# Expert down weights fetched one place later in the queue, and the last stage's first two weight units sent by GpSimd

### Which function is being tuned?

```python
def hierarchical_moe(hn, w_router_group, w_router_expert, w_gate, w_up, w_down):
    ...
    out = jnp.zeros((b * s, d), jnp.float32)
    for e in range(N_EXPERTS):                       # 32 experts, inner width 256
        hid = jax.nn.silu(t @ w_gate[e]) * (t @ w_up[e])
        out = out + (hid @ w_down[e]).astype(jnp.float32) * comb[:, e:e + 1]
    return out.astype(hn.dtype).reshape(b, s, d)

def second_block(...):
    ...
        h = h + jnp.concatenate([att_out, rnn_out], axis=-1) @ w_out[i]
        hn = rms_norm(h, ffn_norm[i])
        h = h + hierarchical_moe(hn, ...)
        gate = jax.nn.sigmoid(rms_norm(h, ple_norm[i]) @ w_ple_gate[i])   # 2048 x 2048
        h = h + gate * (p[i] @ w_ple_up[i])                               # 256 x 2048
```

### What does the change do?

The down weights of pair 0 are sent between the last output units (as soon as the attention is done with their place) and no longer after the routing is known. In the loop, the down weights of the next pair stand behind the next pair's gate-up, where before those of the current pair stood ahead of it; the wait is on the same event. At the end of the loop this sends the down weights of pair 0 once more. The first two ple units leave SyncE's queue: GpSimd sends them as one transfer, once both half-0 pieces of the extra pair 0 have landed, and TensorE waits for both before the first product. `WUP` now waits until the extra down weights have landed. Some small tiles move to make room, and a small tile of row numbers and the input `p` are sent a little later.

```diff
@@ -91,7 +91,7 @@
         lo, hi = (2048 * s, 2048 * (s + 1)) if half else (UNIT * s, UNIT * (s + 1))
         there = [j for j in range(i) if places[j][0] < SLOTS
                  and (places[j][0] == s or places[j][1] < hi and lo < places[j][2])]
-        signals[s] += 16
+        signals[s] += 0 if key in (("ple", 0), ("ple", 1)) else 16
         places.append((s, lo, hi))
         landed.append(signals[s])
         earlier.append(there[-1] if there else None)
@@ -490,7 +490,7 @@
         YS = big[:, 8256:10304]
         SELP = big[:, 8256:8256 + T2 * PACKED].rearrange("p (t s) -> p t s", t=2)
         SELQ = big[:, 8256 + T2 * PACKED:8256 + (T2 + 1) * PACKED]
-        places_iota = big[:, 18944:18944 + PACKED]
+        places_iota = rowc[:, 16:16 + PACKED]
         PICK = big[:, 10304:10368].rearrange("p (t e) -> p t e", t=2)
         RANK = big[:, 10368:10436].rearrange("p (t e) -> p t e", t=2)
         CW = big[:, 10436:10504].rearrange("p (t e) -> p t e", t=2)
@@ -529,7 +529,7 @@
         dots = small[:, 32:64]
         acts = small[:, 64:80]
         wts = small[:, 80:96]
-        RL = big[:, 14880:14960].rearrange("p (t e) -> p t e", t=2)
+        RL = [big[:, 14880:14920], big[:, 11048:11088]]
         final_rstd = small[:, 28:30]
         ML = small[:, 112:176].rearrange("p (t e) -> p t e", t=2)
         TOPV = small[:, 176:208].rearrange("p (t g e) -> p t g e", t=2, g=2)
@@ -823,8 +823,10 @@
             sp.wait_ge(dotted, PICKS)
             sp.wait_ge(added, len(BY_PE))
             sp.wait_ge(added_dve, len(BY_DVE))
-            sp.dma_start(places_iota, consts[:, CONST_W:CONST_W + PACKED]).then_inc(iota_loaded, 16)
-            for i in range(INDEX["in2", 1, 1, 0], UG):
+            for i in range(INDEX["in2", 1, 1, 0], UG - 2):
+                if i == INDEX["in2", 1, 9, 0]:
+                    sp.wait_ge(qk_ready, 4)
+                    sp.dma_start(places_iota, consts[:, CONST_W:CONST_W + PACKED]).then_inc(iota_loaded, 16)
                 load(i)
             gate_up = experts[:, 0:2, :, :].rearrange("e h p n -> h p e n")
             down = experts[:, 2:3, :, :].rearrange("e h p n -> p (e h) n")
@@ -836,12 +838,18 @@
 
             def load_down(e, expert):
 
-                sp.dma_start(WD[:, e:e + 1, :, :].rearrange("p e f n -> p e (f n)"), down[:, expert, :]).then_inc(dn_loaded[e], 16)
-
+                sp.dma_start(WD[:, e:e + 1, :, :].rearrange("p e f n -> p e (f n)"), down[:, expert, :]).then_inc(dn_loaded, 16)
+
+            sp.wait_ge(attended, 8)
+            sp.wait_ge(route_in, 1)
+            for e in range(2):
+                load_down(e, slice(e, e + 1))
+                load(UG - 2 + e)
             for half in range(2):
                 for e in range(2):
                     sp.wait_ge(w_used, UG - 3 + 2 * half + e)
                     load_half(half, e, slice(e, e + 1))
+            sp.wait_ge(squares, 16)
             sp.dma_start(PIN, A["p_2"][0, 0].rearrange("(t p) n -> p t n", p=P)).then_inc(lru_pin_loaded, 16)
 
             sp.wait_ge(rounds_ready, 1)
@@ -851,25 +859,25 @@
             with sp.Fori(0, n_rounds) as r:
                 with sp.Fori(0, PAIRS // 2 - 1) as i:
                     for p in range(2):
-                        sp.wait_ge(dn_used, r * PAIRS + i * 2 + (p + 1))
-                        for e in range(2):
-                            load_down(e, ds(i * 4 + (2 * p + e), 1))
                         for half in range(2):
                             sp.wait_ge(gu_used, r * (2 * PAIRS) + i * 4 + (2 * p + half + 5))
                             for e in range(2):
                                 load_half(half, e, ds(i * 4 + (2 * p + 2 + e), 1))
+                        sp.wait_ge(dn_used, r * PAIRS + i * 2 + (p + 2))
+                        for e in range(2):
+                            load_down(e, ds(i * 4 + (2 * p + 2 + e), 1))
                 for pair in (PAIRS - 2, PAIRS - 1):
-                    sp.wait_ge(dn_used, r * PAIRS + (pair + 1))
-                    for e in range(2):
-                        load_down(e, slice(2 * pair + e, 2 * pair + e + 1))
+                    nxt = (pair + 1) % PAIRS
                     for half in range(2):
                         sp.wait_ge(gu_used, r * (2 * PAIRS) + (2 * pair + half + 5))
                         for e in range(2):
-                            nxt = 2 * ((pair + 1) % PAIRS) + e
-                            load_half(half, e, slice(nxt, nxt + 1))
-            for j in range(8):
+                            load_half(half, e, slice(2 * nxt + e, 2 * nxt + e + 1))
+                    sp.wait_ge(dn_used, r * PAIRS + (pair + 2))
+                    for e in range(2):
+                        load_down(e, slice(2 * nxt + e, 2 * nxt + e + 1))
+            for j in range(2, 8):
                 if j == 2:
-                    sp.wait_ge(dn_used, n_rounds * PAIRS + 1)
+                    sp.wait_ge(dn_loaded, n_rounds * (32 * PAIRS) + 32)
                     sp.dma_start(WUP, A["w_ple_up_2"][0].rearrange("(k p) n -> p k n", p=P)).then_inc(ple_loaded, 16)
                 if j < SLOTS:
                     sp.wait_ge(gu_loaded[SLOT[UG + j]], n_rounds * (16 * PAIRS) + 16)
@@ -952,6 +960,11 @@
                                 to = e * CAP + t * CAPT
                                 last = pool.tensor_copy(XTE[:, p, 7:16, to:to + CAPT], XPB[:, t, :, ds(at[e][t], CAPT)])
                         last.then_inc(window_ready, 1)
+            for e in range(2):
+                pool.wait_ge(gu_loaded[half_slot(0, e)], n_rounds * (16 * PAIRS) + 16)
+            pool.sem_inc(windows, 1)
+            first = WHOLE.index(ORDER[UG])
+            pool.dma_start(W[:, 0:2, :], units_of_8[first:first + 2].rearrange("u p n -> p u n")).then_inc(gate_loaded, 16)
 
 
         @block.tensor
@@ -1669,8 +1682,7 @@
                         scatter(3, 1 - p, y + 1, added_at + 6)
 
                         pe.wait_ge(selt_kept, r * PAIRS + i * 2 + (p + 1))
-                        for e in range(2):
-                            pe.wait_ge(dn_loaded[e], r * (16 * PAIRS) + i * 32 + 16 * (p + 1))
+                        pe.wait_ge(dn_loaded, r * (32 * PAIRS) + i * 64 + 32 * (p + 1))
                         for n in range(4):
                             for f in range(2):
                                 for e in range(2):
@@ -1716,7 +1728,10 @@
                     pe.wait_ge(set_free, 2 * SETS + 2 * (n - 1))
                 for j in range(2):
                     u = UG + 2 * n + j
-                    pe.wait_ge(w_loaded[SLOT[u]], LANDED[u])
+                    if n == 0:
+                        pe.wait_ge(gate_loaded, 16)
+                    else:
+                        pe.wait_ge(w_loaded[SLOT[u]], LANDED[u])
                     for t in range(T2):
                         for k in range(8):
                             if n == 0 and t == 0:
...
```

More of the change, by code:

```diff
@@ L603, in two_blocks @@
         gu_loaded = [sem(f"gu_loaded{s}") for s in range(SLOTS)]
-        dn_loaded = [sem(f"dn_loaded{e}") for e in range(2)]
+        dn_loaded, gate_loaded = sem("dn_loaded"), sem("gate_loaded")
         gu_used, dn_used = sem("gu_used"), sem("dn_used")
@@ L2097, in _ @@
                         t, c = what
-                        square_parts(out2_added, 4 * t + c + 1, t, c, XC.rearrange("p b s -> p (b s)")[:, 0:CH], squares)
+                        to = XC.rearrange("p b s -> p (b s)")[:, 0:CH] if t == 0 else big[:, 5632:5632 + CH]
+                        square_parts(out2_added, 4 * t + c + 1, t, c, to, squares)
                         if t == 1 and c == 2:
@@ L2570, in logits @@
                 dve.wait_ge(routed, t + 1)
-                TS(RL[:, t, 0:4], ps[:, 0:4], rstd[:, t:t + 1], None, ALU.mult)
-                TS(RL[:, t, 8:40], ps[:, 4:36], rstd[:, t:t + 1], None, ALU.mult).then_inc(logits_ready, 1)
+                TS(RL[t][:, 0:4], ps[:, 0:4], rstd[:, t:t + 1], None, ALU.mult)
+                TS(RL[t][:, 8:40], ps[:, 4:36], rstd[:, t:t + 1], None, ALU.mult).then_inc(logits_ready, 1)
             def convolve(t):
@@ L2646, in choose_experts @@
                 for g in range(2):
-                    seen = RL[:, t, 0:8] if g == 0 else ML[:, t, :]
+                    seen = RL[t][:, 0:8] if g == 0 else ML[:, t, :]
                     dve.max(TOPV[:, t, g, :], seen)
@@ L2659, in choose_experts @@
                         m = ML[:, t, :].rearrange("p (g e) -> p g e", g=4)
-                        TT(m, RL[:, t, 8:40].rearrange("p (g e) -> p g e", g=4), pick.unsqueeze(2).to_broadcast([P, 4, 8]), ALU.mult)
+                        TT(m, RL[t][:, 8:40].rearrange("p (g e) -> p g e", g=4), pick.unsqueeze(2).to_broadcast([P, 4, 8]), ALU.mult)
                         dve.drain()
@@ L2667, in choose_experts @@
                 TT(PICK[:, t, :], ONE[:, t, 0, :], ONE[:, t, 1, :], ALU.add).then_inc(comb_ready, 1)
-                TS(GEXP[:, t, :], RL[:, t, 0:4], TOPV[:, t, 0, 0:1], None, ALU.subtract)
```

(4 more changed lines are left out.)

### Where does the old version spend its time?

The page is one execution under the profiler, slowest core; times in us unless marked ns, Lnnn a source line. Parts: engine busy times, 40 slices in busy tenths (PEclk is TensorE's granted clock), DMA queues, the critical chain, the costliest instruction groups (busy, mean ns, idle before and its releaser), DMA issues.

```text
span 3193.4 us, 24147 instructions
## 1 busy us (share of the span) xinstructions
PE 2912.7 (91%) x7992; PEld 1291.8 (40%) x7992; DVE 1239.8 (39%) x1933; ACT 550.0 (17%) x1310; POOL 698.2 (22%) x657
## 2 busy tenths in 40 slices
PE   8999998899989999897688888887889999999999
PEld 3444444344444444343233333333444543333344
DVE  0201004635454443444766755644542232322220
ACT  1111001112121110111313211221222121000010
POOL 0000001323223222332434443334500010110000
PEclk9999999999999999999898888988999999999999
DMA  9877887999999999999999999999987779999972
GB/s 373 318 283 289 298 350 306 415 422 421 421 422 420 421 421 421 421 421 420 409 421 407 421 421 422 421 422 421 411 334 267 258 310 427 429 428 429 428 314 79
DMA packets 140819, 1208.77 MB, mean 379 GB/s; under 512 B 15616, under 2 KB 18224, under 8 KB 20144
## 3 DMA queue, kind: packets, MB, share of 16 engines
q1 hardware_dynamic: 66656, 670.13, 52.2%
q0 software_dynamic: 74064, 537.41, 40.7%
HBM read 1205.38 MB, written 2.10 MB: 378 GB/s over the span
## 4 chain that ended last, share of the span: by engine, by line
PE 48%; DMA 40%; DVE 4%; issue 3%; DVEq 2%; ACT 1%; POOL 1%; SPq 0%; ACTq 0%; POOLq 0%
DMA W<-in_peer_expert_down,big 31%; PE bank L996 14%; PE bank L1562 7%; DMA W<-experts 7%; PE bank L986 6%; PE bank L1654 5%; PE bank L1172 3%; PE bank L1724 3%; PE bank L1063 3%; DVE W L2728 2%; DVEq L2484 2%; PE bank L1636 2%; PE bank L1678 1%; DMA XT<-in_peer_expert_up,big 1%; DMA W<-units_of 1%
## 5 line engine op out<-in xcount | busy, mean ns | idle before, releaser
L2728 DVE CUSTOM_DVE_ANT_0 W<-W,big 128x2048 f32<-128x2048 f32 x256 | 586.3, 2291 | 744.3 <-DMA W<-in_peer_expert_down,big 743.1
L912 POOL DMA_INDIRECT W<-in_peer_expert_down,big x256 | 341.0, 1332 | 1233.8 <-DVE small L2728 676.9
L1562 PE MATMUL bank<-XT,big 128*128 128x512 f32 x488 | 305.0, 783 | 193.9 <-ACT big L2009 163.2
L996 PE MATMUL bank<-W,XT 128*128 128x512 f32 x672 | 295.2, 597 | 0.0
L1562 PE MATMUL bank<-XS,big 128*128 128x512 f32 x536 | 248.6, 607 | 26.9 <-ACT big L2009 18.8
L1562 PEld LDWEIGHTS bank<-XT,big 128*128 128x128 f32 x488 | 119.6, 255 | 368.7 <-issue 275.0
L2001 ACT ACTIVATE small<-small 128x1 f32<-128x1 f32 x256 | 51.9, 203 | 1257.3 <-DVE small L2728 1249.0
L1562 PE MATMUL bank<-W,big 128*128 128x512 f32 x512 | 236.2, 605 | 19.2 <-ACT big L2009 15.7
L1654 PE MATMUL bank<-W,XS 128*64 128x512 f32 x1024 | 224.9, 593 | 5.3 <-DMA W<-experts 5.3
L986 PE MATMUL bank<-W,XT 128*128 128x512 f32 x480 | 211.4, 598 | 9.6 <-DMA W<-units_of 8.5
L1172 PE MATMUL bank<-W,XT 128*128 128x512 f32 x464 | 204.2, 593 | 1.7 <-ACT big L1810 1.7
(11 more groups left out here) (371 smaller groups left out, 2576.3 us busy)
## 6 DMA issues: line engine op xcount, KB each, us to landing
W<-units_of SPq DMA_DIRECT2D x102, 2048.0 KB, 8.3
W<-experts SPq DMA_DIRECT2D x68, 2048.0 KB, 17.1
W<-units_of SPq DMA_DIRECT2D x128, 1024.0 KB, 9.5
big<-experts SPq DMA_DIRECT2D x32, 2048.0 KB, 12.3
W<-in_w_in SPq DMA_DIRECT2D x32, 1024.0 KB, 11.5
W<-in_w_ret_branch SPq DMA_DIRECT2D x16, 1024.0 KB, 12.7
W<-in_w_out SPq DMA_DIRECT2D x16, 1024.0 KB, 10.7
W<-in_w_peer_query SPq DMA_DIRECT2D x16, 1024.0 KB, 11.9
```

What stands on the lines that cost most here:

```text
L912: pool.indirect_dma_start(down_row(n), None, down_t, row).then_inc(down_in[n % DOWN_ROWS], 16)
L996: mm = pe.matmul(out, lhs(k), slot(i)[:, k, :], start=first and k == 0, stop=last and k == ks - 1)
L1562: mm = pe.matmul(bank[4 * (n // P) + c][:, :], DIAG[:, m % 4, :], up_row(n)[:, c * CH:(c + 1) * CH], start=n % P == 0, stop=n % P == P - 2)
L2728: dve.tensor_tensor_reduce(out=down_row(n), in0=down_row(n), in1=HN[n // P], scale=1.0, scalar=0.0, op0=ALU.mult, op1=ALU.add, accum_out=d ...
```

### What were the times without the change?

| | before |
|---|---|
| measured time, median | 3193.91 us |
| span of the profiled execution | 3193.4 us |
| TensorE busy | 2912.7 us, 91% |
| VectorE / ScalarE / GpSimd busy | 39% / 17% / 22% |
| mean DMA rate over the span | 379 GB/s |
| 2640 to 2740 us: TensorE busy, DMA share, rate | 99.92 us of 100, 1.00, 427 GB/s |
| 2860 to 3000 us: the same | 137.90 us of 140, 1.01, 428 GB/s |
| 3080 to 3140 us: the same | 60.00 us of 60, 0.48, 175 GB/s |

### What happened to the run time?

About level: a run takes 0.37% more time than it did.

The changed kernel takes 3206.3 us (median of 5 runs, 3205.05 to 3207.51), against 3193.91 us (3193.34 to 3197.41) for the kernel before on the same chip: ratio 1.0037, 95% interval 1.0027 to 1.0048. It is slower by some 12 us. The profiled execution after has a span of 3205.7 us, before 3193.4 us.

What follows compares the result with a forecast made beforehand. It took the expert pairs as bound first by TensorE, then by transfers, and the ple stage, once started, by TensorE. 3193.9 + 7.5 for the later ple start gave about 3201.4 us, range 3193.5 to 3208.

Steps and rivals of the forecast that it cites:

- The new order of the down weights wins nothing: Expert pairs: better order could win at most some 7.5 us over ten pairs; none of it expected to be won.
- The two queues share the rate evenly: Ahead of the last stage: at an even share GpSimd's 4.2 MB take 19.6 us and land at 3071 to 3073.
- 6 to 8 us later: Start of the ple stage: TensorE needs both first units to begin, so it starts 6 to 8 us later.
- The extra 4.2 MB of down weights are added: End of the pair loop: pair 0's extra down weights add 4.2 MB, 9.8 us of transfers.
- the last stage bound by TensorE once started: Ple stage: behind its later start it is bound by TensorE; no extra time was given.
- the up weights would land near 3087 and delay nothing: Ple stage: WUP lands near 3087, is needed near 3100, and delays nothing.
- The strongest way to the other side: GpSimd's transfer lands before 3064 and earlier down weights cover the pairs' 7.5 us deficit: 3187 us; faster by over 0.2%, chance 0.06.
- The forecast of +7.5 us: Whole kernel: the later start of the ple stage, 7.5 us, is all that is added to 3193.9 us.

### Why was the prediction right in direction and short in size?

**The main cause.** The changed kernel is 12.4 us slower because the last stage starts some 10 us later. TensorE waits for one transfer of 4.2 MB that holds the first two weight units, and the transfer, sent by GpSimd, shares the DMA engines with SyncE's queue, which keeps them full with bytes that are not needed yet. In the trace it took 24.0 us, from 3051.67 to 3075.7, in a stretch in which the engines moved 426 to 429 GB/s in all; TensorE stood ready from 3065.5. With the same transfer cut in two and each half waited for by itself, everything else kept, the kernel took 3194.95 us against 3194.43 us before (ratio 1.0003, interval 0.9993 to 1.0013). That one edit gives all of it back, within the interval.

**"The new order of the down weights wins nothing" was right.** The prediction said that the saturated run of transfers is anchored to the end of pair 0, since the send of pair 1's down weights waits for pair 0's last product in either order, and that the DMA engines are half idle just ahead of it. With the new order alone the kernel took 3195.12 us, ratio 1.0002 (0.9992 to 1.0012), and the DMA share from 2614 to 2616 us was 0.50, as before. The first pair's down weights, sent at 2520 and 2527 us, only left more idle time at 2582 to 2594 us, where the DMA share after the change is 0.01.

**"The two queues share the rate evenly" was right; the transfer's two ends were missing.** The prediction had the 4.2 MB sent at about 3050.5 us, 19.6 us of data at half of the rate, and a landing at 3071 to 3073. Once it ran, GpSimd's transfer got slightly more than half: from 3055.6 to 3073.6 us its queue moved 4.13 MB in 252 packets, 54% of the engines' time, and SyncE's queue 3.57 MB in 249. What the sum lacked is the time around the data: no packet of it moved in the first 3.8 us after the sending, and it landed 1.7 us after its data were through. It was also sent 1.2 us later than forecast, at 3051.67, because the pairs of this execution ended 1.1 us later than before. So it landed at 3075.7, and the term of the sum "6 to 8 us later", taken as 7.5, was in truth 9.9 us (12.24 us from the last expert product to the first of the last stage before, 22.14 after). The Trainium skill (DMA: Bandwidth & Descriptors, Issuing engines are not separate DMA queues) states that transfers started by different engines run on the same 16 DMA engines and interleave; the trace agrees, with packets of both queues in nearly equal number (252 and 249) through the stretch.

**"The extra 4.2 MB of down weights are added" was right, but they are only one of two causes, each enough without the other.** With everything in SyncE's one queue, the units behind the extra down weights, the kernel took 3206.75 us, as slow as the changed one: there the extra bytes are ahead of what TensorE needs. With GpSimd's transfer kept and no extra down weights at all it took 3203.39 us, ratio 1.0028 (1.0016 to 1.0040): there other transfers, which nobody needs yet, take the share. With the split transfer the extra bytes are still sent and cost nothing measurable. So a cure needs only that the first 2.1 MB arrive in time. In SyncE's one queue they did not, although each unit was sent and waited for by itself there: the first landed at 3072.9, behind the extra down weights.

**Missed altogether: TensorE's clock.** The prediction had the last stage bound by TensorE once started and gave it no extra time. While TensorE stood waiting for 10.29 us its granted clock fell to 0.50 (1.2 GHz), and the first 64 products took 29.11 us instead of 27.70; the last stage as a whole took 129.94 us instead of 128.6. Where the wait was 0.85 us (the split transfer) they took 27.70. The Trainium skill (TensorE: Matmul & The Clock Gate, Part 1) says that the throttled state is the default and activity releases it; the trace agrees, with 0.50 from 3070 to 3078 us and 1.00 from 3079, after the products had begun at 3075.76.

**The rest.** The forecast that the up weights would land near 3087 and delay nothing held: sent at 3080.40, landed 7.4 us later, needed at 3104.9. The strongest way to the other side, GpSimd's transfer landing before 3064 and the pairs gaining a lead, fell on both counts: it landed at 3075.7, and with the new order alone the pairs took 466.46 us against 466.16 before. The loop over the pairs took 1.4 us more in the trace after, in which one landing took 22.95 us instead of 21.45. Such a single long landing also stands in the traces of three of the four experiments (22.3 to 22.6 us), in no fixed pair, the split-transfer kernel of unchanged time among them; the traces of the kernel before and of the new order alone have none. With one trace of each kernel, whether this belongs to the change stays open.

The account closes: -0.3 us up to the pairs, +1.4 in them, +9.9 between the pairs and the last stage, +1.3 in the last stage make 12.3 us, the difference of the two spans. The forecast of +7.5 us was short by 2.4 us in the wait, 1.3 us in the last stage and 1.1 us ahead of both.

### What carries over to other kernels?

In this kernel, with the DMA engines saturated, an urgent transfer in a queue of its own did not come first. It got about half of the rate and landed about when it would have landed in the one queue. The urgent piece also had to be small: a queue of its own, and in it one transfer and one semaphore for each part that is used by itself, so that the first part's bytes and not the whole's set the start. Neither did it alone: two parts with a wait each, in the one queue behind the extra down weights, came as late as the single transfer in its own queue. To forecast such a landing, add to the bytes the time before the first packet and after the last. Sending the first two units from SyncE ahead of the extra down weights, the plainest cure, was not tried. Before reordering prefetches, look for the send that anchors the saturated stretch and for the DMA share just ahead of it: if there is idle time there, earlier bytes elsewhere buy nothing.

### What did the runs show of the hardware?

- Of two transfers sent 0.6 us apart in GpSimd's queue, against a full SyncE queue, the first landed after 14.5 us and the second after 23.8 us: the first was served ahead of the second, and the second came no later than the single transfer of the same bytes did (24.0 us).
- Two full queues sent nearly equal numbers of packets, not of bytes: 252 and 249 in 18 us with the down weights beside GpSimd's transfer, 258 and 259 in 16 us with the up weights and a later unit beside it. SyncE's packets were smaller in the second case (some 8 KB against 16 KB while the up weights were in flight), so GpSimd's queue had 61% of the engines' time there against 54%, and its 4.19 MB took 21.5 us instead of 24.0.
- Under this load GpSimd's transfer moved nothing for 3.8 us after its sending (3.5 us in the kernel with the split transfer, 3.9 in the one without the extra down weights), and landed 1.7 us after its data were through.
- A wait of 7.7 to 10.3 us ahead of the last stage cost 1.4 to 2.8 us more in its first 64 products (29.11, 29.36 and 30.47 us against 27.70), which a sum of waits alone does not hold. The dearest start followed the shortest wait, of 7.7 us: there the products began at 3073.06 and ran at a granted clock of 0.50 until 3078, while those of the changed kernel began at 3075.76; in both traces the clock was back at 1.00 from 3079.
